# A hybrid decoder block on eight cores: two more rooms in the ring of weights, splits, squares and turns at other places

## The chip, the cores and the metric
One Trainium2 chip (trn2), eight cores, one program on all of them, no traffic between cores. The metric is the device time of the slowest core in microseconds (us). PE is TensorE, DVE VectorE, ACT ScalarE, POOL GpSimd; SP is SyncE, which here only issues transfers.

## What is computed
One layer over 512 tokens of 2048 features, all in float32: a normed input is projected into the inputs of two token mixers (a gated linear recurrence, and an attention with compressed, selected and window branches), both outputs are merged by sigmoid gates, projected, normed and added; then a SwiGLU feed-forward block, normed and added.

```python
xn = rms_norm(h, pre_mix_g)
proj = xn @ w_in
oa = hgrn2_mixer(qa, fa, ia, ga, lb)
ya = (norm(oa) * a_norm_g * silu(ga)) @ w_proj_a
yb = nsa_mixer(qb, kc, vc, ks, vs, kw, vw, nsa_g, ...) @ w_proj_b
mix = (sigmoid(merge_a) * ya + sigmoid(merge_b) * yb) @ w_out
h = h + rms_norm(mix, post_mix_g)
ff = (silu(hn @ w_gate) * (hn @ w_up)) @ w_down
h = h + rms_norm(ff, post_ffn_g)
```

With 512 tokens all eight blocks of the selection are chosen, so selection and window see the same causal set.

## The kernel before
Each core owns 64 tokens, rolled to the end of the sequence, and computes all else for them. What is needed of all tokens (keys, values, forget gates, compression's inputs) every core computes in five rounds, C, F0, F1, K and V. There both operands are split into a rounded high part and the rest (`x_hi`, `x_lo`, `w_hi`, `w_lo`), and three products are summed. What only the own tokens need is a direct float32 product, two units side by side on half of PE's columns.

**The stream.** All weights come as one list of 512 units of 512 KB, `STREAM` (lines 94 to 119), and every engine's program walks this list. In order: the rounds with blocks of own products between their units (qa, sg, ma, qb, mb and compression's w1k, w1v), the blocks mb2 and mb3, then eight units X0 to X7 (x by tokens) with sixteen units I0 to I15 and the blocks pb between them, then pa0 to pa3, o0 to o3, the gate and up blocks g0, u0 to g10, u10, and d0 to d3. "o2 unit 0" below is the first unit of block o2.

**The ring.** SP issues one load for each unit, in order (`load`, line 449). The rooms that a unit can land in are a ring, laid out by hand in `slot_at` and planned ahead of the program (lines 382 to 399): a unit takes the room at the ring's front, and its load waits until PE is done with the unit that had the room last. Where another tensor dies, its bytes are handed back to the ring after the named unit (`handed_back`, line 181), and `until` takes rooms out again. SP waits in order: a load that waits holds up all behind it.

**Splits.** Units of the rounds, of w1k, w1v and X are split: `split_hi` (line 1036) on ACT writes the high part into one of three high rooms at 0, 4 and 8 KB, taken in turn (`n % SPLIT_RING`), and `split_lo` (line 1397) on DVE the rest. They stand in the programs a fixed number of units ahead, X units `X_AHEAD` (line 128).

**Squares.** In round C, x is split as well, tile by tile (`round_x` on ACT, `rest_x` on DVE). Its squares are summed for the norm: POOL squares pairs 0 to 2 and ACT pairs 3 to 7, POOL adds pairs 1 to 3 to pair 0 (`add_squares`, line 494), DVE adds pairs 5 to 7 to pair 4 and then all together (line 1569). PE takes the sums ahead of qa0 unit 5 (line 695).

**Compression.** After w1k and w1v, ACT copies the hidden units out (`take_hidden`), PE turns them (`turn_hidden`, line 677), ACT takes the gelu, PE the second product (`compress_out`), ACT adds its bias.

**Softmax.** Sixteen steps stand at units V7, mb1 4, mb1 6, mb2 0 to 7, mb3 0 to 4: score on PE, maximum on DVE, exponent on ACT, weight on DVE, turn on PE, copy on ACT, values on PE, with a copy of each pair's result on DVE (line 1685). A step's score waits for the exponent of the step before. The keys' splits (`round_keys` on ACT, line 1126, and its rest on DVE, line 1703) stand at the units of `SPLIT_AT` (line 156). The rounding of the recurrence's attention (`PARTS_AT`) stands at mb2 4 to 6 and mb3 1.

Of the kernel before, what the change touches and what calls it, by code (L numbers as in the profile page):

```python
# [21 lines left out]
F32 = mybir.dt.float32  # L22
# [8 lines left out]
P = 128  # L31
# [22 lines left out]
SCRATCH = 4096  # L54
SPLIT_RING = 3
SPLIT_AHEAD = 5
X_AHEAD = 8
SPARE = 3
RAW_BASE = 12 - SPLIT_RING + SPARE
Z_AT = 129.8125  # L60
# [64 lines left out]
SPLIT_NO = {u: n for n, u in enumerate(SPLIT_UNITS)}  # L125


def splits_at(u):

    return [n for n, v in enumerate(SPLIT_UNITS) if n >= 2 and u == max(v - (X_AHEAD if STREAM[v][0] == "X" else SPLIT_AHEAD), SPLIT_UNITS[n - 2])]  # L130

# [21 lines left out]

PARTS = ["cmp0", "cmp1", "q"]

SPLIT_AT = {("V", 4): "k0", ("V", 5): "q", ("V", 6): "k1", ("V", 7): "k2", ("mb1", 5): "k3"}

DECAYED_AT, SIGMOID_AT = ("mb2", 2), [("I", 1), ("I", 3), ("I", 4), ("I", 5)]
PARTS_AT = [("mb2", 4), ("mb2", 5), ("mb2", 6), ("mb3", 1)]
# [8 lines left out]
def hybrid_block(nc, w, x_t, x_tok, x_own, w_gate, vecs, consts, mask, rope_k, pe, w2, b2, g_post, g_postf, out):  # L168
    with ExitStack() as ctx:
# [11 lines left out]
        for reader, places in ((("V", 1), [48, 52, 80, 84]),  # L181
                               (("V", 3), [56, 60, 88, 92]),
                               (("V", 5), [64, 68, 96, 100]),
                               (("V", 7), [72, 76, 104, 108]),
                               (("mb2", 3), [Z_AT + 28]),
                               (("mb3", 0), [Z_AT + 44]),
                               (("mb3", 3), [Z_AT + 32]),
                               (("mb3", 4), [Z_AT + 48, Z_AT + 68, 121]),
                               (("mb3", 6), [Z_AT + 36]),
                               (("mb3", 7), [Z_AT + 40, Z_AT + 72]),  # L190
                               (("X", 0), [Z_AT + 52, Z_AT + 56]),
                               (("X", 7), [0, 4, 8])):
            handed_back[AT[reader]] = list(range(len(slot_at), len(slot_at) + len(places)))
            slot_at += places

        until = {slot_at.index(Z_AT + kb): AT[last_user] for kb, last_user in (
            (28, ("o2", 4)), (32, ("o2", 4)), (36, ("g0", 7)), (40, ("g0", 7)))}
        raw = [at(f"w_raw{r}", [P, UNIT], F32, kb) for r, kb in enumerate(slot_at)]

        low = [at(f"w_lo{r}", [P, UNIT], F32R, kb) for r, kb in enumerate(slot_at)]  # L200
# [1 line left out]
        XH = at("x_hi", [P, DT, T], F32R, 48)  # L202
        XL = at("x_lo", [P, DT, T], F32R, 80)
        XO = at("own_x", [P, DT, OWN], F32, 112)
        YF = [at(f"weighed_x{i}", [P, T], F32, 112 + 2 * i) for i in range(2)]
        GAB = [at(f"merge_gates{j}", [P, T], F32, kb) for j, kb in enumerate((116, 118, Z_AT, Z_AT + 2))]

# [284 lines left out]
        @block.gpsimd  # L492
        def _(pool):
            def add_squares(g):
                if g <= 2:
                    pool.drain()
                    pool.tensor_tensor(XS[:, 2 * g:2 * g + 2, :], XS[:, 2 * g:2 * g + 2, :], XS[:, 2 * g:2 * g + 2, :], ALU.mult)
                    pool.drain()
                else:
                    pool.wait_ge(sq_done, g - 2)  # L500
                if not g:
                    return
                o = pool.tensor_tensor(XS[:, 0:2, :], XS[:, 0:2, :], XS[:, 2 * g:2 * g + 2, :], ALU.add)
                if g == 3:
                    o.then_inc(half_summed, 1)
                else:
                    pool.drain()


            for g in range(8):  # L510
                k = slice(2 * g, 2 * g + 2)
                pool.wait_ge(x_in[g], 16)
                if g == 0:
                    pool.wait_ge(first_x, 16)
                    pool.wait_ge(vec_in, 16)
                gain = vec[:, V_PRE + 2 * g:V_PRE + 2 * g + 2].unsqueeze(2).to_broadcast([P, 2, OWN])
                pool.tensor_tensor(XO[:, k, :], XS[:, k, PAST:T], gain, ALU.mult).then_inc(xo_ready, 1)
                if g <= 2:
                    pool.wait_ge(x_lo, 2 * g + 2)
                    add_squares(g)  # L520
                if g == 4:
                    add_squares(3)

            wait_unit(pool, AT["X", 7])
            pool.dma_start(GP[0:1], g_post).then_inc(gp_in, 16)
            for kb in (28, 32):
                wait_unit(pool, last[slot_at.index(Z_AT + kb)])
            pool.dma_start(XR[:], x_own).then_inc(xr_in, 16)

            pool.wait_ge(m_ready, 4)  # L530
            pool.dma_start(GPF[0:1], g_postf).then_inc(gpf_in, 16)

        @block.tensor
        def _(pe_):
# [111 lines left out]
            def weigh_x(d):  # L646

                u = AT["X", d // 2]
                hi_x, lo_x = whi[SPLIT_NO[u] % SPLIT_RING], low[slot_of[u]]
                wait_split(pe_, u)  # L650
                if d < 2:
                    pe_.wait_ge(past_lo, NT)
                else:
                    pe_.wait_ge(yf_ready, d - 1)
                o = ps[:, d % 2, :]
                for c in range(NT):
                    s = slice((d % 2 * NT + c) * P, (d % 2 * NT + c + 1) * P)
                    mm(o, hi_x[:, s], AH[:, c, :], c == 0, False)
                    mm(o, hi_x[:, s], AL[:, c, :], False, False)
                    done = mm(o, lo_x[:, s], AH[:, c, :], False, c == NT - 1)  # L660
                done.then_inc(unit_done if d % 2 else y_done, 1)
# [29 lines left out]
            def side(name, q, s):  # L691
# [24 lines left out]
                if here == ("F0", 0, 0):  # L716
                    pe_.wait_ge(glog_out, 1)
                    mm(ps[:, 7, 192:240], sum_dup, GL[:], True, True).then_inc(glog_dup, 1)
                if here == ("F0", 6, 0):
                    turn_hidden(0)  # L720
                if here == ("F0", 7, 0):
                    compress_out(0)
                if here == ("F0", 7, 1):
                    pe_.wait_ge(cmp_biased, 1)
                    mm(ps[0:DH, 6, 384:T], rot[0:DH, 0:DH], flat(cmpo[0][:]), True, True).then_inc(crot_done, 1)
                if here == ("F1", 0, 0):
                    turn_hidden(1)
                if here == ("F1", 0, 1):
                    compress_out(1)
                if here == ("F1", 1, 1):  # L730
                    pe_.wait_ge(cmp_biased, 2)
# [85 lines left out]
            def turn_late(n):  # L817
                pe_.wait_ge(late_out, n + 1)
                if n == 1:
                    wait_taken(pe_, OWN_BLOCKS[-1])  # L820
                if n >= 2:
                    pe_.wait_ge(m_ready, n - 1)
                for c in range(4):
                    o = mm(ps[:, 2 + n % 2, c * OWN:(c + 1) * OWN], ob[n % 2][:, c * P:(c + 1) * P], sum_halves, True, True)
                o.then_inc(late_turned, 1)

            def spread_gain(n):
# [46 lines left out]
                mm(ps[0:OWN, 2 + j % 2, :], sum_halves, ob[j % 2][:], True, True).then_inc(d_summed, 1)  # L874

            def all_tokens(u, name, q):
                hi_w, lo_w = whi[SPLIT_NO[u] % SPLIT_RING], low[slot_of[u]]
                rnd = ROUND_NAMES.index(name)
                if (name, q) == ("C", 0):

# [45 lines left out]
                    done.then_inc((even_done, unit_done)[j], 1)  # L926

            def hidden_cmp(u, x, q):
                hi_w, lo_w = whi[SPLIT_NO[u] % SPLIT_RING], low[slot_of[u]]
                wait_split(pe_, u)  # L930
                if q == 0:
                    pe_.wait_ge(parts_lo, PARTS.index("cmp0") + x + 1)
# [96 lines left out]
        def _(act):  # L1029
# [6 lines left out]
            def split_hi(n):  # L1036
                u = SPLIT_UNITS[n]
                r = slot_of[u]
                if n >= SPLIT_RING:

                    act.wait_ge(unit_done, SPLIT_UNITS[n - SPLIT_RING] + 1)
                act.wait_ge(landed[r], 16 * use_of[u])
                act_fn(whi[n % SPLIT_RING][:], raw[r][:], ACT.Copy).then_inc(hi_ready, 1)  # L1043

            def first_unit():

# [149 lines left out]
            def side(name, q):  # L1196
# [6 lines left out]
                    act_fn(lbt[:, 0:2, :], lbt[:, 0:2, :], ACT.Exp).then_inc(lb_exp, 1)  # L1203
                if here in (("o2", 0), ("d0", 4)):
                    load_root()
                if name == "C" and 2 <= q <= 5:
                    for g in ((3,), (4,), (5, 6), (7,))[q - 2]:
                        square_x(g)
                if here == ("qa0", 5):
                    act.wait_ge(sums_done, 1)  # L1210
# [54 lines left out]
                for s in range(2):  # L1265
# [3 lines left out]
                    if k is not None:  # L1269
                        if 0 <= k - TURN_LAG < STEPS:  # L1270
                            take_probs(k - TURN_LAG)
                        if k < STEPS:
                            exponentiate(k)
                if here in SPLIT_AT:
                    what = SPLIT_AT[here]
                    if what == "q":
                        round_queries()
                    else:
                        round_keys(int(what[1]))
# [109 lines left out]
        def _(dve):  # L1389
# [5 lines left out]
                dve.drain()  # L1395

            def split_lo(n):
                r, p = slot_of[SPLIT_UNITS[n]], n % SPLIT_RING
                dve.wait_ge(hi_ready, n + 2)
                tt(low[r][:], raw[r][:], whi[p][:].bitcast(F32), SUB).then_inc(lo_ready, 1)  # L1400

# [143 lines left out]
            def side(name, q):  # L1545
# [23 lines left out]
                if here == ("C", 5):  # L1569

                    for g in (5, 6, 7):
                        dve.wait_ge(sq_done, g - 2)
                        tt(XS[:, 8:10, :], XS[:, 8:10, :], XS[:, 2 * g:2 * g + 2, :], ADD)
                        then()
                    dve.wait_ge(half_summed, 1)
# [102 lines left out]
                for s in range(2):  # L1678
                    k = STEP_AT.get((name, q, s) if s else here)
                    if k is not None:  # L1680
# [6 lines left out]
                            maxima(k)  # L1687
                        if 0 <= k - 1 < STEPS:
                            weigh(k - 1)
                if here in SPLIT_AT:  # L1690
                    what = SPLIT_AT[here]
                    if what == "q":
                        for half in range(2):

# [39 lines left out]
                if name in LATE and q == 3:  # L1734
# [2 lines left out]
                    wait_taken(dve, OWN_BLOCKS[-1])  # L1737
                    if j >= 2:
                        dve.wait_ge(late_turned, j - 1)
                    tt(ob[j % 2][:], GAB[j][:], ps[:, j % 2, :], MUL)  # L1740
                    then()
                    tt(ob[j % 2][:], ob[j % 2][:], GB[j][:], ADD).then_inc(late_out, 1)
                if name[0] == "o" and q == 2 and name != "o0":
                    gain_out(int(name[1]) - 1)
                if here == ("g0", 0):
# [181 lines left out]
```

## Time and profile before

| what | us |
|---|---|
| two runs | 946.7 and 967.23 |
| their median | 956.96 |
| the profiled execution, its own time | 946.83 |
| its span, slowest core (2) | 944.9 |
| spans of the eight cores | 939.0 to 944.9 |
| span of core 0 | 941.1 |

The span runs from the first to the last instruction of the program; the time holds 1.9 us around it. Times in rows count from the span's start. In the slices of the page each digit is a fortieth of the span in tenths of busy time. A row of an engine's timeline gives start, length, engine, line, operation, what it writes and reads, the count, and in brackets the engine's idle time before it and what ended it. Unless a row says otherwise it is of core 2.

### The profile page before, as it was taken

What the parts mean: (1) busy time and instruction counts of PE and PEld (TensorE: products, weight loads), DVE (VectorE), ACT (ScalarE), POOL (GpSimd) and SP (SyncE); (2) the same over time, 40 slices, a digit from 0 to 9 for tenths busy, and PEclk for the clock granted to TensorE, in tenths of its full rate; (3) what the DMA queues carried; (4) which work ended last, traced back from release to release, by engine and by line L of the source; (5) the groups of instructions that cost most, each with busy time, mean ns of one, the idle gap of its engine ahead of it and who ended that gap; (6) DMA issues with size and microseconds to landing.
All of it is one profiled execution on the core that took longest, in us unless ns stands there. A gap on an engine that the chain in (4) does not pass through costs nothing.

```text
span 944.9 us, 11138 instructions; the slowest of 8 cores (939.0 to 944.9 us)
## 1 busy us (share of the span) xinstructions
PE 864.2 (91%) x4371; PEld 449.6 (48%) x4379; DVE 249.9 (26%) x427; ACT 208.9 (22%) x336; POOL 24.2 (3%) x21
## 2 busy tenths in 40 slices
PE   8999999999999999999999999999998777676765
PEld 7767776656666676557763343323332222111110
DVE  4666454233446445641112020000000000000001
ACT  3624352212232124546311230010000001000000
POOL 4500000000000000000000000000000000000000
PEclk8999999999999999999999998878888999999999
DMA  8978556889876899679989999999999999999995
GB/s 249 331 218 260 185 190 206 289 271 292 272 280 223 279 282 339 226 245 341 323 263 327 327 334 327 341 324 343 327 340 330 339 324 343 321 347 318 349 322 196
DMA packets 77347, 277.34 MB, mean 294 GB/s; under 512 B 8976, under 2 KB 9136, under 8 KB 77232
## 3 DMA queue, kind: packets, MB, share of 16 engines
q1 hardware_dynamic: 77152, 276.10, 88.8%
q8 instruction: 35, 0.57, 0.3%
q0 software_dynamic: 144, 0.54, 0.2%
q14 instruction: 16, 0.13, 0.1%
HBM read 275.03 MB, written 0.52 MB: 292 GB/s over the span
## 4 chain that ended last, share of the span: by engine, by line
PE 71%; DMA 25%; ACT 1%; DVE 1%; issue 1%; DVEq 0%; SPq 0%; ACTq 0%
PE ps L536 71%; DMA w_raw<-in_w 25%; PE ps L584 1%; DVEq L1395 0%; ACT probs L1114 0%; DVE y L1815 0%; ACT w_hi L1043 0%; DVE w_lo L1400 0%; DVE negmax L1525 0%; ACT junk L1189 0%; PE ps L765 0%; ACT own_out L1085 0%; PE ps L680 0%; ACT cmp_hidden_by_block L1170 0%; DVE merge_gates L1728 0%
## 5 line engine op out<-in xcount | busy, mean ns | idle before, releaser
L536 PE MATMUL ps<-w_raw,h_gained 128*64 128x512 f32 x704 | 193.9, 686 | 20.8 <-DMA w_raw<-in_w 20.1
L536 PE MATMUL ps<-w_raw,hidden 128*64 128x512 f32 x352 | 95.0, 616 | 40.1 <-DMA w_raw<-in_w 39.1
L536 PEld LDWEIGHTS ps<-w_raw,h_gained 128*64 128x64 f32 x704 | 49.1, 151 | 144.9 <-issue 85.9
L536 PE MATMUL ps<-x_hi,w_hi 128*128 128x512 f32 x256 | 103.4, 408 | 2.8 <-ACT w_hi L1052 2.8
L536 PE MATMUL ps<-w_raw,own_x 128*64 128x512 f32 x448 | 104.5, 600 | 0.1
L1400 DVE TENSOR_TENSOR w_lo<-w_raw,w_hi 128x1024 fp32r<-128x1024 f32 x55 | 70.6, 1288 | 113.8 <-ACT w_hi L1043 113.1
L536 PE MATMUL ps<-x_hi,w_lo 128*128 128x512 f32 x256 | 100.2, 396 | 0.0
L536 PE MATMUL ps<-x_lo,w_hi 128*128 128x512 f32 x256 | 99.8, 394 | 0.0
L1043 ACT ACTIVATE w_hi<-w_raw 128x1024 fp32r<-128x1024 f32 x55 | 58.0, 1056 | 95.4 <-DMA w_raw<-in_w 60.5
L536 PEld LDWEIGHTS ps<-w_raw,hidden 128*64 128x64 f32 x352 | 18.0, 134 | 115.6 <-DMA w_raw<-in_w 95.8
L1771 DVE TENSOR_SCALAR up_out<-ps,rstd_h 128x512 f32<-128x512 f32 x11 | 8.3, 751 | 202.4 <-PE ps L536 202.4
L536 PEld LDWEIGHTS ps<-x_hi,w_hi 128*128 128x128 f32 x256 | 48.9, 192 | 24.2 <-issue 11.0
L536 PEld LDWEIGHTS ps<-x_hi,w_lo 128*128 128x128 f32 x256 | 48.6, 190 | 10.7
L536 PEld LDWEIGHTS ps<-w_raw,own_x 128*64 128x64 f32 x448 | 28.9, 136 | 52.1 <-issue 51.3
L536 PEld LDWEIGHTS ps<-x_lo,w_hi 128*128 128x128 f32 x256 | 48.7, 190 | 9.8
L1355 ACT ACTIVATE own_out<-ps,rstd_h 128x512 f32<-128x512 f32 x11 | 7.6, 687 | 167.3 <-PE ps L536 167.3
L536 PE MATMUL ps<-w_raw,merged 128*64 128x512 f32 x128 | 31.3, 597 | 0.0
L1373 ACT ACTIVATE own_out<-ps 128x512 f32<-128x512 f32 x4 | 2.4, 597 | 129.6 <-PE ps L536 129.6
L1794 DVE TENSOR_TENSOR y<-ps,g_postf 64x512 f32<-64x512 f32 x4 | 2.7, 682 | 103.3 <-ACT junk L1189 103.3
L536 PEld LDWEIGHTS ps<-consts,own_out 128*128 128x128 f32 (+1 forms) x184 | 22.1, 192 | 14.6 <-issue 11.1
L536 PE MATMUL ps<-w_hi,x_hi 128*128 128x512 f32 x64 | 26.9, 421 | 0.0
L536 PE MATMUL ps<-att_hi,w_hi 128*128 128x512 f32 x64 | 25.9, 405 | 0.0
(282 smaller groups left out, 860.4 us busy)
## 6 DMA issues: line engine op xcount, KB each, us to landing
w_raw<-in_w SPq DMA_DIRECT2D x503, 512.0 KB, 17.9
w_raw<-in_x_tok SPq DMA_DIRECT2D x8, 512.0 KB, 9.6
x_in<-in_x_t SPq DMA_DIRECT2D x7, 512.0 KB, 15.0
x_in<-in_x_t SPq DMA_DIRECT2D x2, 256.0 KB, 7.6
w_raw<-in_w SPq DMA_DIRECT2D x2, 256.0 KB, 8.0
cmp_in_k<-cmp_in_k SPq DMA_DIRECT2D x2, 256.0 KB, 5.6
cmp_in_v<-cmp_in_v SPq DMA_DIRECT2D x2, 256.0 KB, 6.5
rope_k<-in_rope_k SPq DMA_DIRECT2D x1, 512.0 KB, 6.3
```

Of the source, the lines that this page charges most:

```text
L536: return nc.tensor.matmul(o, l, r, start=start, stop=stop, skip_group_check=True)
L584: o = nc.tensor.transpose(ps[:, 5, c * P:(c + 1) * P], PB[k % 3][:, c * P:(c + 1) * P], ident)
L1043: act_fn(whi[n % SPLIT_RING][:], raw[r][:], ACT.Copy).then_inc(hi_ready, 1)
L1355: act_fn(og[j % 2][:], ps[:, 4 * (j % 2), :], ACT.Identity, scale=rh[:]).then_inc(gate_out, 1)
L1373: act_fn(ob[j % 2][:], ps[:, j % 2, :], ACT.Copy).then_inc(d_out, 1)
L1400: tt(low[r][:], raw[r][:], whi[p][:].bitcast(F32), SUB).then_inc(lo_ready, 1)
L1771: ts(ou[j % 2][:], ps[:, 4 * (j % 2) + 1, :], rh[:], None, MUL).then_inc(up_out, 1)
L1794: tt(Y[:, j * T:(j + 1) * T], ps[0:OWN, 2 + j % 2, :], GPF[:, j * T:(j + 1) * T], MUL).then_inc(d_gained, 1)
```

## The change
- **Rooms.** Room 8 (the third high room) goes to the ring after V7 instead of X7, and a new room at 8 KB of the second region (the two buffers `own_out`) after I0, until o0 unit 5. To make this possible X units use only the high rooms 0 and 1 in turn (`HI_OF`), and the late outputs go to two buffers `late_out` at 112 KB, where the weighed x was.
- **X units' splits** stand 6 units ahead instead of 8.
- **Keys' splits**: key 2 at V6 with key 1, key 3 at V7; none at mb1 5.
- **Squares**: ACT squares all pairs; POOL waits until all of `x_lo` is written and then does its three adds.
- **Compression**: both turns half a unit later (from F0 6, first half, to its second half; from F1 0, first half, to its second), and the second output from the second half of F1 0 to the first of F1 1.

```diff
-X_AHEAD = 8
+X_AHEAD = 6
...
+HI_OF = [n % SPLIT_RING if STREAM[u][0] != "X" else STREAM[u][1] % 2 for n, u in enumerate(SPLIT_UNITS)]
...
-SPLIT_AT = {("V", 4): "k0", ("V", 5): "q", ("V", 6): "k1", ("V", 7): "k2", ("mb1", 5): "k3"}
+SPLIT_AT = {("V", 4): ["k0"], ("V", 5): ["q"], ("V", 6): ["k1", "k2"], ("V", 7): ["k3"]}
...
-                               (("V", 7), [72, 76, 104, 108]),
+                               (("V", 7), [72, 76, 104, 108, 8]),
...
-                               (("X", 7), [0, 4, 8])):
+                               (("I", 0), [Z_AT + 8]),
+                               (("X", 7), [0, 4])):
...
-            (28, ("o2", 4)), (32, ("o2", 4)), (36, ("g0", 7)), (40, ("g0", 7)))}
+            (28, ("o2", 4)), (32, ("o2", 4)), (36, ("g0", 7)), (40, ("g0", 7)), (8, ("o0", 5)))}
...
+        obl = [at(f"late_out{i}", [P, T], F32, 112 + 2 * i) for i in range(2)]
...
             def add_squares(g):
-                if g <= 2:
-                    pool.drain()
-                    pool.tensor_tensor(XS[:, 2 * g:2 * g + 2, :], XS[:, 2 * g:2 * g + 2, :], XS[:, 2 * g:2 * g + 2, :], ALU.mult)
-                    pool.drain()
-                else:
-                    pool.wait_ge(sq_done, g - 2)
-                if not g:
-                    return
+                pool.wait_ge(sq_done, g + 1)
...
-                if g <= 2:
-                    pool.wait_ge(x_lo, 2 * g + 2)
-                    add_squares(g)
-                if g == 4:
-                    add_squares(3)
+            pool.wait_ge(x_lo, DT)
+            for g in (1, 2, 3):
+                add_squares(g)
...
-                if here == ("F0", 6, 0):
+                if here == ("F0", 6, 1):
                     turn_hidden(0)
...
-                if here == ("F1", 0, 0):
+                if here == ("F1", 0, 1):
                     turn_hidden(1)
-                if here == ("F1", 0, 1):
+                if here == ("F1", 1, 0):
                     compress_out(1)
...
-                    act.wait_ge(unit_done, SPLIT_UNITS[n - SPLIT_RING] + 1)
+                    user = max(v for v in range(n) if HI_OF[v] == HI_OF[n])
+                    act.wait_ge(unit_done, SPLIT_UNITS[user] + 1)
...
-                if name == "C" and 2 <= q <= 5:
-                    for g in ((3,), (4,), (5, 6), (7,))[q - 2]:
+                if name == "C" and 1 <= q <= 5:
+                    for g in ((0,), (1, 2), (3,), (4, 5), (6, 7))[q - 1]:
                         square_x(g)
...
-                        dve.wait_ge(sq_done, g - 2)
+                        dve.wait_ge(sq_done, g + 1)
...
-                    tt(ob[j % 2][:], GAB[j][:], ps[:, j % 2, :], MUL)
-                    then()
-                    tt(ob[j % 2][:], ob[j % 2][:], GB[j][:], ADD).then_inc(late_out, 1)
+                    tt(obl[j % 2][:], GAB[j][:], ps[:, j % 2, :], MUL)
+                    then()
+                    tt(obl[j % 2][:], obl[j % 2][:], GB[j][:], ADD).then_inc(late_out, 1)
```

## Rows read from the trace of the kernel before
**Rows 1.** The page, busy tenths in 40 slices of the span.
```profile
PE   8999999999999999999999999999998777676765
...
DMA  8978556889876899679989999999999999999995
```
**Rows 2.** The chain that ended last, in order of time: start, us, what.
```profile
551.29 150.05 PE ps L536 x601
701.35 20.80 DMA w_raw<-in_w
```
**Rows 3.** Stretches: us, busy time by engine, then granted clock, DMA share, GB/s.
```profile
412.00:480.00 68.00, 67.42 (x496) 48.78 (x492) 10.92 (x14) 29.32 (x41) 0.00 (x0) 1.00 0.99 326
...
484.00:488.00 4.00, 4.00 (x44) 3.30 (x44) 0.00 (x0) 0.80 (x2) 0.68 (x1) 1.00 0.05 22
...
492.00:500.00 8.00, 6.42 (x34) 2.60 (x32) 2.95 (x5) 0.00 (x0) 0.00 (x0) 1.00 1.00 293
500.00:700.00 200.00, 198.79 (x823) 73.96 (x824) 19.27 (x35) 24.14 (x52) 1.03 (x2) 0.85 1.00 333
```
**Rows 4.** SP's queue, 481 to 489 us: its waits, one issue, issue to landing.
```profile
SPq L458 <- PE ps L536: 6.3, 3, 5.3
...
486.16 0.33 SPq L458 DMA_DIRECT2D w_raw<-in_w  x1
...
DMA to landing us min/median/max: 5.8/7.3/9.4
```
**Rows 5.** Timelines of round C; third, one line of POOL (min/median/max ns).
```profile
18.36 2.40 POOL L503 TENSOR_TENSOR x_in<-x_in 128x1024 f32<-128x1024 f32 x1
...
18.56 3.29 DVE L1400 TENSOR_TENSOR w_lo<-w_raw,w_hi 128x1024 fp32r<-128x1024 f32 x1 [2.09 <-ACT w_hi L1043]
...
L503 POOL TENSOR_TENSOR x_in<-x_in x3: 2404/2667/3186, 18.4 to 34.9; 128x1024 f32<-128x1024 f32 x3
...
44.51 1.41 DVE L1415 SCALAR_TENSOR_TENSOR x_lo<-x_in,vecs,x_hi 128x512 fp32r<-128x512 f32 x2
47.56 1.22 DVE L1400 TENSOR_TENSOR w_lo<-w_raw,w_hi 128x1024 fp32r<-128x1024 f32 x1 [1.64 <-ACT w_hi L1043]
...
54.68 0.23 DVE L1580 COPY square_sum_own<-square_sum_x 128x128 f32<-128x128 f32 x1
...
47.43 1.04 ACT L1063 ACTIVATE x_in<-x_in 128x1024 f32<-128x1024 f32 x1
...
57.39 1.05 PE L536 MATMUL ps<-ones,square_sum_x 128*128 128x1 f32 x8
```
**Rows 6.** Core 0, the last of x_lo on DVE and the sums on PE.
```profile
43.14 1.41 DVE L1415 SCALAR_TENSOR_TENSOR x_lo<-x_in,vecs,x_hi 128x512 fp32r<-128x512 f32 x2
...
53.56 1.02 PE L536 MATMUL ps<-ones,square_sum_x 128*128 128x1 f32 x8 [0.23 <-DVE square_sum_own L1580]
```
**Rows 7.** Idle PE and the clock: PE's timeline; stretch 10:18 of core 2, of core 1.
```profile
10.15 2.08 PE L536 MATMUL ps<-x_hi,w_hi 128*128 128x512 f32 x4 [2.85 <-ACT w_hi L1052]
...
493.70 4.51 PE L536 MATMUL ps<-w_raw,oa 128*64 128x512 f32 x20 [1.58 <-DVE oa L1723]
...
10.00:18.00 8.00, 7.85 (x22) 6.20 (x23) 5.82 (x7) 4.20 (x7) 6.29 (x4) 0.61 1.02 339
...
10.00:18.00 8.00, 7.60 (x27) 6.18 (x28) 5.68 (x6) 4.69 (x7) 5.95 (x4) 0.79 1.00 342
```
**Rows 8.** PE's waits, 100 to 140 us (us, times, longest); PE's timeline in the softmax.
```profile
PE ps L680 <- ACT cmp_hidden_by_block L1170: 0.9, 2, 0.5
...
365.20 0.58 PE L536 MATMUL ps<-keys_lo_over_hi,q_hi_first 128*128 128x512 f32 x1 [0.74 <-ACT probs L1114]
...
395.72 0.33 PE L536 MATMUL ps<-probs_cmp_t,v_cmp 32*64 32x64 f32 x4 [1.02 <-DVE ob L1685]
...
397.15 0.58 PE L536 MATMUL ps<-keys_hi_over_lo,q_hi_second 128*128 128x512 f32 x1 [0.49 <-ACT probs L1114]
...
412.89 0.52 PE L584 MATMUL ps<-consts,probs 128*128 128x128 f32 x3 [0.58 <-DVE probs L1535]
```

More of the change, by code:

```diff
@@ L648, in weigh_x @@
                 u = AT["X", d // 2]
-                hi_x, lo_x = whi[SPLIT_NO[u] % SPLIT_RING], low[slot_of[u]]
+                hi_x, lo_x = whi[HI_OF[SPLIT_NO[u]]], low[slot_of[u]]
                 wait_split(pe_, u)
@@ L823, in turn_late @@
                 for c in range(4):
-                    o = mm(ps[:, 2 + n % 2, c * OWN:(c + 1) * OWN], ob[n % 2][:, c * P:(c + 1) * P], sum_halves, True, True)
+                    o = mm(ps[:, 2 + n % 2, c * OWN:(c + 1) * OWN], obl[n % 2][:, c * P:(c + 1) * P], sum_halves, True, True)
                 o.then_inc(late_turned, 1)
@@ L876, in all_tokens @@
             def all_tokens(u, name, q):
-                hi_w, lo_w = whi[SPLIT_NO[u] % SPLIT_RING], low[slot_of[u]]
+                hi_w, lo_w = whi[HI_OF[SPLIT_NO[u]]], low[slot_of[u]]
                 rnd = ROUND_NAMES.index(name)
@@ L928, in hidden_cmp @@
             def hidden_cmp(u, x, q):
-                hi_w, lo_w = whi[SPLIT_NO[u] % SPLIT_RING], low[slot_of[u]]
+                hi_w, lo_w = whi[HI_OF[SPLIT_NO[u]]], low[slot_of[u]]
                 wait_split(pe_, u)
@@ L1039, in split_hi @@
                 if n >= SPLIT_RING:
-                    act.wait_ge(unit_done, SPLIT_UNITS[n - SPLIT_RING] + 1)
+                    user = max(v for v in range(n) if HI_OF[v] == HI_OF[n])
+                    act.wait_ge(unit_done, SPLIT_UNITS[user] + 1)
                 act.wait_ge(landed[r], 16 * use_of[u])
-                act_fn(whi[n % SPLIT_RING][:], raw[r][:], ACT.Copy).then_inc(hi_ready, 1)
+                act_fn(whi[HI_OF[n]][:], raw[r][:], ACT.Copy).then_inc(hi_ready, 1)
             def first_unit():
@@ L1273, in side @@
                             exponentiate(k)
-                if here in SPLIT_AT:
-                    what = SPLIT_AT[here]
+                for what in SPLIT_AT.get(here, []):
                     if what == "q":
@@ L1397, in split_lo @@
             def split_lo(n):
-                r, p = slot_of[SPLIT_UNITS[n]], n % SPLIT_RING
+                r, p = slot_of[SPLIT_UNITS[n]], HI_OF[n]
                 dve.wait_ge(hi_ready, n + 2)
@@ L1689, in side @@
                             weigh(k - 1)
-                if here in SPLIT_AT:
-                    what = SPLIT_AT[here]
+                for what in SPLIT_AT.get(here, []):
                     if what == "q":
```

## The prediction, made before the change was run
> **What bounds the kernel now.** I read the slices of the page first. In the row of PE the first thirty slices stand at 9 and the last ten at 5 to 8; in the row of DMA it is the other way round: holes in the first half, then 9 to the end [rows 1]. So one resource bounds the first part and another the last. The chain of waits says where they change places: PE's matmuls carry it alone for 150.05 us from 551.29, and from 701.35 on each piece is a landing weight tile [rows 2]. From 701 to the end PE is ahead of the weights, so no edit that saves PE time there can move the end. The end is the moment at which the DMA engines began to run without a break, plus the bytes that were left.
>
> So the third view is the table of stretches around the last break [rows 3]. From 412 to 480 us the DMA share is 0.99 at 326 GB/s; from 484 to 488 it is 0.05; from 492 it is 1.00, and from 500 to 700 it is 1.00 at 333 GB/s. That break of about 4 us is the last one. All that happens before it counts only through two numbers: when DMA starts again, and how many weight units are in by then. I call the first the restart.
>
> The waits of SP's queue show what makes the break: between 481 and 489 SP waits for PE 6.3 us, 5.3 of them in one wait, and then issues at 486.16 [rows 4]. By the ring's order this is the load of the third block after the late projections (o2, unit 0), which goes into a room that is handed back when unit 7 of the weighed x (X7) is done, and so do the next three. The earliest of these lands 5.8 us after its issue [rows 4].
>
> **The two rooms.** Before, rooms 0, 4 and 8 are all handed back after X7, and the ring holds 39 rooms by then, so o2 units 0 to 3 wait for X7. After, room 8 is in the ring since V7 and a room in the old output buffer (8 in the second region) since I0: the ring holds 41, and following the loop o2 unit 0 waits for I12 and unit 1 for I13, both done ahead of X7. Two more units are thus issued before the break, and at the restart DMA stands two units further. A unit is 512 KB, at 333 GB/s 1.57 us; two are **3.15 us**. They fit into the 4 us of the break, so DMA doesn't run into PE again. Bounds: nothing, if something else paces DMA there; 4.0 us, the whole break. The later rooms and their end (the output buffer's room is given up after o0 unit 5) fall into the stretch where DMA is full anyway.
>
> **All squares on ScalarE.** Before, POOL squares the first three pairs of x tiles and adds pairs 1 to 3 to pair 0 early, while DVE adds pairs 5 to 7 later. After, ACT squares all pairs: three more instructions of 1.04 us [rows 5]. Two fall into ACT's waits for weights, the third puts off one split by less than its own length, well ahead of that unit's turn on PE; I count nothing, and 1 us if that cover were gone. But POOL now starts its three adds only when DVE has written the last x_lo, at 44.51 + 1.41 = 45.92 [rows 5]. What is queued behind: DVE's last add waits for POOL's third, then come the two instructions that make the sums' input, and PE waits for these ahead of the sums at 57.39 with the rest of qa0 and the whole round C queued behind it.
>
> The rows show that POOL and DVE don't work side by side here. POOL's add of 18.36 takes 2.40 us; DVE's split that begins at 18.56 takes 3.29 us, against 1.22 for the same one at 47.56: it stands still until POOL is through [rows 5]. So I add both: from 45.92 three POOL adds (7.20 us) and DVE's work from 47.56 to 54.91 (7.35 us) give 60.5. PE is at its sums at 57.39: a wait of **+3.1 us**. Bounds: nothing, if the adds run side by side (POOL would end at 53.1 and DVE some 2 us later); and 5.5 us with POOL's longest add, 3.19 us [rows 5], for each of the three. I take 3.1, which goes by the rows nearest in shape. On core 0, which starts earlier, PE waits at its sums already [rows 6]; there the same addition (44.55 + 14.55 = 59.1 against 53.56) gives 5.5 us, from an earlier end (941.1 us), so it doesn't become the slowest.
>
> The Trainium skill (SBUF — State Buffer, section Who interferes with whom) has this as a rule that speaks against the edit: a DVE instruction with two inputs in SBUF and a POOL instruction that reads SBUF shut each other out for a whole instruction, whichever comes first. By it POOL's adds and DVE's adds exclude each other as the split and the add of the rows do, and the wait is the 3.1 us above; by the durations alone it would be none. The trace agrees where it has the pair (3.29 against 1.22 us).
>
> **The clock after that wait.** At the start PE is idle for 2.85 us and then runs at a mean granted clock of 0.61 from 10 to 18 us on core 2 (part of the time at the lower of its two levels), which loses 0.39 of 8 us = 3.1 us; on core 1, 0.79 and 1.7 us [rows 7]. After the idle 1.58 us ahead of 493.70 the clock stays at 1.00 [rows 3, 7]. A wait of 3.1 us is nearer to the first. I take **+1.7 us**, between nothing and 3.4.
>
> **Compression's turns.** PE waits twice, 0.9 us in all, for ACT's copy of the hidden units [rows 8]. The turns move half a round unit later, behind 12 more matmuls, and the copy is late by no more than 0.5 us each time: **-0.9 us**, bounds nothing and -0.9. The second output moves on by half a unit too, so its bias comes after ACT's sigmoids, still ahead of the turn that needs it. If that cover were gone it costs up to the 0.9 again.
>
> **Keys' splits.** The fourth key's split leaves mb1, where it holds up the softmax: PE waits 0.74 us for the exponent at 365.20 [rows 8]. It goes to V7, and the third to V6, where neither ACT nor DVE has a softmax step yet; V7 has one key as before. **-0.7 us**, bounds nothing and -0.7.
>
> **X units' splits.** Asked for 6 units ahead instead of 8, X0's split moves from mb3 unit 0 to unit 2, X1's from unit 5 to unit 7. At unit 0 the split takes 1.22 us of DVE [rows 5], and PE waits 1.02 and 0.49 us for what is behind it [rows 8]: -1.5. At unit 2 it stands behind the last part of the attention's rounding and ahead of the next maximum: +1.2. X1's split goes to a place where no softmax step is left: the 0.58 us ahead of 412.89 go [rows 8]. Together **-0.9 us**, bounds -2.1 and +1.1. The X units now use two high rooms in turn; each waits for the X unit two before, which is done a whole X unit and its followers earlier: nothing.
>
> **The sum.** The restart moves by +3.1 + 1.7 - 0.9 - 0.7 - 0.9 = +2.3 us, and DMA is 3.15 us further: -0.9 us. The profiled execution took 946.83 us (span 944.9 and 1.9 around it): **945.9 us**. The median of the runs shown, 956.96, is of two that lie 20.5 us apart, and the profiled one is beside the lower.
>
> **Rivals.** (B) The wait doesn't come. For it: the adds' times are rough on POOL, and DVE alone was done 2.5 us early. Against it: the pair of rows 5 is one of four alike in the first 40 us. The restart then moves by -2.5, the gain is 5.7 us: 941.2. (C) The rooms give nothing, because the eight cores share what feeds them and the break only moves. For it: all cores run dry at about the same time. Against it: 0.05 in the break is idle, not slow. 946.83 + 2.3 = 949.1, no change that can be told. (D) Slower: the wait at the sums is the long one, 5.5 us, as every POOL add first waits for a DVE instruction, and the lower clock lasts as on core 2 (3.1 us): the restart moves by 8.6 - 2.5 = +6.1, against 3.15: 949.8 us. It decides from a wait whose cost with the clock is over 5.7 us. For it: POOL's adds before have a median of 2.67 and a longest of 3.19. Against it: these longer ones contain DVE's time, which the sum has already.
>
> **How the numbers follow.** The forecast has 0.40, B 0.27, C 0.13, D 0.20. The likeliest case's own range is 942 to 949. The range for 8 in 10 goes from 938.5 (B, with the whole break won and a few tenths of a per cent of scatter) past D to 956, half way to the higher of the two runs shown. Two per cent, about what a measurement of this kernel can tell from no change, is 19 us. The best that the terms allow is 4.0 of the break and 2.5 of restart, the worst is +6 to +9: all cases lie within it, and only scatter between runs lies outside. Faster 0.03, within 0.93, slower 0.04.
>
> **What would show it.** In the profile of the changed kernel: PE waits some 3 us for DVE's own-token sum at about 57 to 60 us, with POOL's three adds between 46 and 56 and DVE's adds stretched beside them, and the granted clock falls right after; no waits for compression's copy; no waits at 365 and 412, a longer one at the maximum after X0's split; the DMA break before the restart down to a quarter or half, and o2's units 0 and 1 issued ahead of X7's end. A span that is unchanged with the break at its old length would prove C, a span of 939 without a wait at the sums B. The whole is wrong if DMA has a break after 500 us, for then the end doesn't hang on the restart.

## The result and the profile after

The changed kernel took 959.47 us (median of 22 executions), the kernel before 947.87 (21). The ratio on record is 1.0067, with a 95% interval of 1.0035 to 1.0099: it leaves out the slow executions, seven of the 22 and five of the 21, but still counts six of the 13 that lie between 958.6 and 962.7 us, while the other nine lie between 947.2 and 951.8 (median 949.6, 0.3% above the 947.1 of before). So it is slower by a little, where 945.9 and no change were forecast; the median lies outside the range given. The profiled execution, 950.55 us with a span of 948.6 on core 0, is one of the nine. In each of the 13 one or two pairs of cores take 953 to 961 us; none of them left a trace, so why stays open.

The slices of the changed kernel's page, against [rows 1]:

```profile
PE   8989999999999999989999999998777777777675
...
DMA  8966547889887799769989999999999999999994
```

The shape is the same: PE bounds the first part, DMA the rest. The slice that holds the last break in DMA, the 21st, shows 8 in both, so the break has to be looked at in finer stretches. The chain that ended last on core 0 (start, us, what), against [rows 2]; from 637 us on most of it is landing weight tiles, before (core 2) from 701.35:

```profile
29.66 17.96 DMA w_raw<-in_w
47.70 1.07 ACT w_hi L1040
48.79 1.51 DVE w_lo L1396
50.30 3.35 DVEq L1391
53.73 3.25 DVE x_in L1569
57.06 1.23 DVE x_in L1569
58.36 1.23 DVE x_in L1572
60.82 66.55 PE ps L532 x340
...
637.24 19.33 DMA w_raw<-in_w
```

From 48.79 to 60.82 it runs over DVE alone: a split, the adds, and 3.35 us put down to DVE's queue and to no instruction. The timelines of core 0 in round C, against [rows 5, 6]: POOL, DVE, PE.

```profile
46.82 9.09 POOL L501 TENSOR_TENSOR x_in<-x_in 128x1024 f32<-128x1024 f32 x3 [13.73 <-DVE x_lo L1411]
...
45.33 1.41 DVE L1411 SCALAR_TENSOR_TENSOR x_lo<-x_in,vecs,x_hi 128x512 fp32r<-128x512 f32 x2
48.79 1.51 DVE L1396 TENSOR_TENSOR w_lo<-w_raw,w_hi 128x1024 fp32r<-128x1024 f32 x1 [2.06 <-ACT w_hi L1040]
50.23 8.06 DVE L1569 TENSOR_TENSOR x_in<-x_in 128x1024 f32<-128x1024 f32 x3
58.36 1.23 DVE L1572 TENSOR_TENSOR x_in<-x_in 128x1024 f32<-128x1024 f32 x1
...
60.44 0.23 DVE L1576 COPY square_sum_own<-square_sum_x 128x128 f32<-128x128 f32 x1
...
55.14 1.08 PE L532 MATMUL ps<-w_raw,own_x 128*64 128x512 f32 x4
60.82 1.40 PE L532 MATMUL ps<-ones,square_sum_x 128*128 128x1 f32 x8 [4.60 <-DVE square_sum_own L1576]
...
62.58 1.97 PE L532 MATMUL ps<-w_raw,own_x 128*64 128x512 f32 x4
...
67.21 0.63 PE L532 MATMUL ps<-x_hi,w_hi 128*128 128x512 f32 x1
...
68.57 0.39 PE L532 MATMUL ps<-x_lo,w_hi 128*128 128x512 f32 x1
```

POOL begins at the end of x_lo, as predicted, and the three adds of each engine take turns: 2.69 us for each of DVE's, 3.03 for each of POOL's. PE waits 4.60 us. What follows is to be read in the lengths of the matmuls: the same four own products take 1.08 us ahead of the wait and 1.97 behind it, and the round's matmuls 0.63 us up to 68 and 0.39 after. That is the lower of the two clock levels, for 7 us. The stretches (columns as in [rows 3, 7]), core 0 and then core 2:

```profile
58.00:66.00 8.00, 5.18 (x18) 3.30 (x19) 5.99 (x13) 1.21 (x2) 0.00 (x0) 0.71 0.42 157
...
410.00:425.00 15.00, 15.00 (x138) 9.16 (x137) 5.82 (x16) 5.38 (x11) 0.00 (x0) 0.90 0.68 217
...
484.00:488.00 4.00, 4.00 (x40) 3.33 (x37) 0.00 (x0) 0.41 (x1) 0.00 (x0) 1.00 1.05 343
488.00:492.00 4.00, 4.00 (x27) 3.14 (x27) 0.00 (x0) 1.28 (x2) 0.32 (x1) 1.00 0.70 283
492.00:496.00 4.00, 4.00 (x38) 2.29 (x36) 0.98 (x5) 1.54 (x10) 0.36 (x1) 1.00 0.63 197
...
500.00:700.00 200.00, 185.38 (x850) 67.45 (x844) 20.65 (x37) 24.15 (x52) 1.03 (x2) 0.98 1.00 332
...
56.00:64.00 8.00, 6.86 (x21) 4.69 (x22) 4.46 (x11) 1.21 (x2) 0.00 (x0) 0.50 0.51 182
...
410.00:425.00 15.00, 15.00 (x142) 9.83 (x140) 4.10 (x12) 6.30 (x11) 0.00 (x0) 1.00 0.92 311
```

The break in DMA, 4 us at a share of 0.05 on core 2 of before [rows 3], is on core 0 now 8 us at 0.70 and 0.63, so 2.7 us of standing; after 500 there is none. Core for core the gain is smaller than these rows suggest: from 14 us ahead of X7's end to 9 us behind it DMA stood for 4.1 us on the mean of the cores before and for 2.2 after, and on core 0 for 2.8 in both (worked out from the DMA records of each core). Core 0's clock falls a second time after 410 us, core 2's doesn't. SP's queue from 481 to 493 us, against [rows 4], and the first loads behind X7:

```profile
SPq L463 <- PE ps L532: 11.5, 4, 5.4
...
491.40 0.80 SPq L463 DMA_DIRECT2D w_raw<-in_w  x2
```

By the ring's order these two are o2's units 2 and 3; units 0 and 1 went out at 484.8 and 485.7, as I12 and I13 ended. PE's timeline of core 0 in the softmax, against [rows 8]; between 100 and 140 us PE waits for nothing any more:

```profile
407.24 0.33 PE L532 MATMUL ps<-probs_cmp_t,v_cmp 32*64 32x64 f32 x4 [1.94 <-DVE ob L1681]
408.65 0.38 PE L532 MATMUL ps<-mask_bf,ident_bf 128*128 128x512 bf16 x1 [0.46 <-ACT probs L1111]
```

The waits at 365 and 412 us are gone, and the longer one came where X0's split now stands.

**Where the time went, stage by stage.** The end of a unit is the moment at which PE signals it. Each figure is the mean over the eight cores of the profiled execution, worked out from each core's trace, in us: A from the end of the last x_lo to that of the sums' input, B PE's wait ahead of the sums, C from the sums' start to the end of unit C7, D from there to F1 unit 7, E from V7 to mb3 unit 7, F from there to X7, G from X7 to the end, and the span. (From F1 unit 7 to V7 it is 152.13 in every kernel.)

| kernel | A | B | C | D | E | F | G | span |
|---|---|---|---|---|---|---|---|---|
| before | 9.25 | 0.03 | 10.15 | 139.12 | 57.49 | 69.83 | 457.82 | 941.9 |
| after | 13.92 | 3.98 | 13.39 | 137.79 | 56.51 | 69.82 | 455.39 | 944.0 |
| old squares | 9.40 | 0.01 | 10.15 | 137.81 | 57.32 | 69.83 | 454.78 | 937.4 |
| only squares | 13.92 | 4.38 | 13.39 | 139.11 | 57.50 | 69.83 | 459.29 | 949.8 |
| only rooms | 9.26 | 0.06 | 10.15 | 139.12 | 57.50 | 71.73 | 455.27 | 940.9 |
| rooms, 6 ahead | 9.38 | 0.00 | 10.15 | 139.13 | 57.55 | 69.82 | 455.33 | 939.1 |
| one room, 6 ahead | 9.19 | 0.00 | 10.15 | 139.12 | 57.23 | 69.82 | 456.88 | 940.6 |
| adds on DVE | 13.19 | 3.03 | 12.99 | 137.81 | 57.08 | 69.83 | 455.51 | 943.0 |
| adds early | 7.39 | 0.40 | 10.34 | 137.80 | 56.77 | 69.83 | 453.95 | 935.1 |
| wait filled, 8 | 13.95 | 1.65 | 11.49 | 137.80 | 57.23 | 69.83 | 456.35 | 943.2 |
| wait filled, 18 | 13.91 | 0.53 | 10.94 | 137.79 | 57.66 | 69.83 | 455.52 | 942.5 |
| adds early, X0 late | 7.51 | 0.39 | 10.14 | 137.79 | 55.43 | 69.83 | 454.98 | 934.5 |

From before to after X7 ends 4.5 us later: the sums begin 3.6 later (the wait of 4.0, less 0.4 by which these cores came earlier), C adds 3.2, D takes off 1.3 and E 1.0. G takes off 2.4, and the end is 2.1 us later. Between the sums and C7's end the granted clock is 0.70 to 0.85 on the eight cores of the changed kernel and 1.00 on all eight of before: what C adds is the lower clock.

### The profile page after: what moved, and what is told of

It reads as the page before. It is cut to its first block, busy times and chain, and to the rows that moved or that the text cites. A ratio compares the mean times of both kernels' runs of the same rounds, so it can differ in the third digit from the quotient of the medians.

```text
span 948.6 us, 11144 instructions; the slowest of 8 cores (940.6 to 948.6 us)
## 1 busy us (share of the span) xinstructions
PE 850.1 (90%) x4379; PEld 442.9 (47%) x4379; DVE 247.5 (26%) x427; ACT 211.3 (22%) x339; POOL 16.9 (2%) x18
## 4 chain that ended last, share of the span: by engine, by line
PE 63%; DMA 33%; DVE 2%; ACT 1%; DVEq 1%; issue 0%; SPq 0%; ACTq 0%
PE ps L532 62%; DMA w_raw<-in_w 32%; DMA x_in<-in_x_t 1%; PE ps L580 1%; DVEq L1391 1%; DVE x_in L1569 0%; DVE y L1810 0%; SPq L463 0%; ACT probs L1111 0%; DVE w_lo L1396 0%; DVE x_in L1572 0%; ACT junk L1186 0%; ACT w_hi L1040 0%; PE ps L761 0%; DVE merge_gates L1723 0%
## 5 line engine op out<-in xcount | busy, mean ns | idle before, releaser
L532 PE MATMUL ps<-w_raw,h_gained 128*64 128x512 f32 x704 | 179.4, 625 | 38.1 <-DMA w_raw<-in_w 37.6
L532 PEld LDWEIGHTS ps<-w_raw,h_gained 128*64 128x64 f32 x704 | 42.8, 139 | 156.0 <-DMA w_raw<-in_w 91.5
L1396 DVE TENSOR_TENSOR w_lo<-w_raw,w_hi 128x1024 fp32r<-128x1024 f32 x55 | 67.3, 1229 | 111.2 <-ACT w_hi L1040 110.6
L532 PE MATMUL ps<-att_lo,w_hi 128*128 128x512 f32 x64 | 25.1, 393 | 0.0
```

Source lines behind the costliest of these rows:

```text
L532: return nc.tensor.matmul(o, l, r, start=start, stop=stop, skip_group_check=True)
```

## The experiments

The theory after the result: the whole loss is the place of POOL's adds (columns B and C), and all other edits gain. The rivals: the rooms give nothing and G fell for another reason; the splits or turns cost something; the squares on ACT do.

**The old squares in the changed kernel, and the squares alone in the kernel before.** The first run puts back all of the old squares (shown without the parts on POOL's squares, ACT and DVE), the second makes nothing but their edit:

```diff
...
-            pool.wait_ge(x_lo, DT)
-            for g in (1, 2, 3):
-                add_squares(g)
+                if g <= 2:
+                    pool.wait_ge(x_lo, 2 * g + 2)
+                    add_squares(g)
+                if g == 4:
+                    add_squares(3)
...
```

> The changed kernel with the squares as before (POOL squares pairs 0 to 2 and adds pairs 1 to 3 early, ACT squares pairs 3 to 7); rooms, splits and compression's turns stay changed. Theory: the loss lies wholly in the squares (a wait at the sums, 4.0 us on the mean of the cores, and a lower clock after it, 3.2 us more up to the end of unit C7), and the other edits gain what their traces show (2.5 us from the end of C7 to that of X7, 2.5 us from there to the end). Then PE doesn't wait at the sums, C7 ends 10.2 us after they begin, X7 ends about 416 us after C7, the end is 455.4 us after X7, and the time is 5 us below the kernel before: 942, ratio 0.995. Rival: the shorter rest after X7 (455.4 against 457.8 us) is no work of the rooms, but comes of reaching X7 later; then the rest is 457.8 again and the time 944.5, ratio 0.9975. Second rival: the edits of splits or turns cost something elsewhere; then X7 ends 418 us or more after C7 and the time is that of the kernel before.

> The kernel before with the edit of the squares alone. Theory: POOL's three adds and DVE's exclude each other, so the sums' input is ready 13.9 us after the last x_lo on every core (before 8.9 to 9.6), PE waits 4 us there and the clock takes 3 us more after it; C7 to X7 stays at 418.6 us and X7 to the end at 457.8; the time is 6 to 7 us above the kernel before: 953.5, ratio 1.007. Rival: the later restart is given back by the transfers, as DMA goes on filling rooms while PE waits at 60 us; then X7 to the end falls by some us, and the time is within 2 us of the kernel before.

Measured: 942.62 us, ratio 0.9952 (0.9939 to 0.9965), and 954.02 us, ratio 1.0069 (1.0055 to 1.0082). Both theories hold in A, B, C and F, and in the times. All that the change does beside the squares gains 4.5 us, and the squares alone lose 6.5 by the ratio (7.9 by the mean span of the one execution profiled). G in the second run is 459.29, not below 457.82: what PE loses at 60 us isn't given back by transfers. One point missed: with the old squares E is 57.32, so the softmax gained 0.2 us there, not 1; from 395 to 425 us the granted clock is 0.94 on all eight cores there, 1.00 before.

**The rooms.** First alone, then with the 6 units ahead, then one room of the two.

```diff
...
+                               (("V", 7), [72, 76, 104, 108, 8]),
...
+                               (("I", 0), [Z_AT + 8]),
...
+            ... (8, ("o0", 5)))}
...
```

> The kernel before with the rooms alone (and what makes them possible: X units in two high rooms, the late outputs in buffers of their own); splits, squares and turns stay where they were. Theory: o2's units 0 and 1 are issued ahead of X7's end, X7 to the end falls from 457.8 to about 455.3 us, all else is unchanged, and the time is 2.5 us below the kernel before: 944.5, ratio 0.9975. Rival: the eight cores share what feeds them, so the two units only move the break; X7 to the end stays at 457.8 and the ratio is 1.000.

Measured: 946.12 us, ratio 0.9986 (0.9976 to 0.9996). G fell as the theory has it, but F rose by 1.9 us, so less was won than expected. PE's and ACT's waits of core 2 from 410 to 490 us show it:

```profile
PE ps L541 <- ACT weighed_x L1162: 1.8, 1, 1.8
...
ACT w_hi L1049 <- PE ps L541: 7.7, 1, 7.7
```

ACT stood 7.7 us for a high room, of which the X units now have two, and its copies of the weighed x queued behind it.

> The kernel before with the rooms and the 6 units in place of 8, nothing else. With the rooms alone, PE waited 1.8 us for ACT's weighed x at 469 us, and mb3 unit 7 to X7 took 71.7 us in place of 69.8. Theory: with two high rooms and 8 units ahead, ACT waits in order for a high room (7.7 us) and the copies of the weighed x queue behind it; with 6 units ahead it doesn't, mb3 unit 7 to X7 is 69.8 us again, X7 to the end 455.3, V7 to mb3 unit 7 falls by up to 0.9 (the split leaves mb3 unit 0); the time is 2.5 to 3.5 us below the kernel before: 944.2, ratio 0.997. Rival: the wait comes from the ring or from the copies' own order; then mb3 unit 7 to X7 stays at 71.7 and the ratio at 0.9986.

> The kernel before with 6 units ahead and one of the two rooms only (room 8 after unit V7; the room in the old output buffer isn't handed over). Theory: each room that the ring has more puts DMA one unit further at the restart, 1.3 to 1.6 us; X7 to the end takes 456.5 us, half way between 457.8 (none) and 455.3 (both), and the time is 945.2, ratio 0.998. Rival: one unit issued ahead of the break is enough to restart DMA as early as two; then X7 to the end is 455.3 and the ratio that of both rooms (0.996).

Measured: 943.80 us, ratio 0.9963 (0.9950 to 0.9976), F 69.82 again; and for one room 946.00 us, ratio 0.9986 (0.9975 to 0.9996), G 456.88. So 8 to 6 units ahead isn't there for the softmax alone: the rooms need it. And with one room G falls by 0.9 us, with both by 2.5. As G lies between 453.95 and 456.35 among kernels with both rooms, and the two intervals of the ratio touch, one room is probably worth less, but how much isn't shown, nor is the rival firmly out. E is 57.55 on the mean with the splits at 6 units ahead, as before, but that hides two cases: 56.44 on cores 0 and 4, whose clock stayed at 1.00 from 395 to 425 us, and 57.4 to 58.1 on the six whose clock was 0.94 there.

**POOL's share.** The three adds on DVE in place of POOL:

```diff
...
-                    dve.wait_ge(half_summed, 1)
+                    for g in (1, 2, 3):
+                        tt(XS[:, 0:2, :], XS[:, 0:2, :], XS[:, 2 * g:2 * g + 2, :], ADD)
+                        then()
```

> The changed kernel without POOL's three adds: DVE does them itself, behind its own three and ahead of the last. Theory: in the changed kernel POOL's adds and DVE's exclude each other, so POOL takes no time off DVE; three adds of 1.23 us on DVE in place of POOL's three of 2.2 make the sums' input ready 11 to 12.8 us after the last x_lo (13.9 in the changed kernel, 9.3 before), DVE's adds take 1.27 us each again in place of 2.69, PE waits about 2 us in place of 4.0, and the time is 1 to 3 us below the changed kernel's lower runs: 947, ratio to the kernel before 1.000. Rival: the adds are slow for another reason (their operands, ACT's squares beside them), POOL and DVE do work side by side; then six adds of 2.69 us on DVE alone make it over 18 us after the last x_lo, PE waits 8 us, and the time is 953 or more.

Measured: 948.71 us, ratio 1.0039 (0.9998 to 1.0081; not told apart from no change); six of its ten executions lie between 946.7 and 948.8. DVE's timeline on core 0:

```profile
45.68 3.83 DVE L1557 TENSOR_TENSOR x_in<-x_in 128x1024 f32<-128x1024 f32 x3
49.58 3.83 DVE L1560 TENSOR_TENSOR x_in<-x_in 128x1024 f32<-128x1024 f32 x3
```

Without POOL each add takes 1.28 us (a third of 3.83), so nothing but POOL made it 2.69. The rival is out. Six adds in a row on one engine are ready 13.19 us after x_lo, sooner than three on each of two (13.92); the wait fell by 1.0 us, half of what was expected, as DVE waits 1.5 to 2.6 us for its split's input ahead of the adds.

**The adds early.**

```diff
-            pool.wait_ge(x_lo, DT)
-            for g in (1, 2, 3):
-                add_squares(g)
+                if g in (4, 5, 6):
+                    add_squares(g - 3)
```

> The changed kernel, with POOL's three adds moved ahead of its multiplications for x tiles 10 to 15 (each add still waits for its own pair's square), so that they lie at about 20 to 35 us and not behind the last x_lo. ACT squares all pairs, as in the changed kernel. Theory: what costs is the place of the adds, not the squares on ACT; the sums' input is ready 9 to 10 us after the last x_lo as before, PE waits there less than 0.5 us, the clock stays, and the time is 5 us below the kernel before: 942, ratio 0.995, like the variant with the old squares. Rival: the squares on ACT themselves delay the splits that PE needs in round C, or early adds shut out DVE's splits; then unit C7 ends later than in the kernel before by the difference, and the time is 944 or more.

Measured: 941.85 us, ratio 0.9946 (0.9932 to 0.9960). The gain came, but the adds lie later than expected, as they wait for ACT's squares. POOL, DVE and PE on core 0:

```profile
36.25 2.70 POOL L501 TENSOR_TENSOR x_in<-x_in 128x1024 f32<-128x1024 f32 x1 [14.01 <-ACT x_in L1059]
...
40.25 2.83 POOL L501 TENSOR_TENSOR x_in<-x_in 128x1024 f32<-128x1024 f32 x1
...
43.85 2.41 POOL L501 TENSOR_TENSOR x_in<-x_in 128x1024 f32<-128x1024 f32 x1
...
39.95 3.67 DVE L1410 SCALAR_TENSOR_TENSOR x_lo<-x_in,vecs,x_hi 128x512 fp32r<-128x512 f32 x2
43.92 3.42 DVE L1395 TENSOR_TENSOR w_lo<-w_raw,w_hi 128x1024 fp32r<-128x1024 f32 x1 [0.29 <-ACT w_hi L1039]
...
56.21 1.02 PE L531 MATMUL ps<-ones,square_sum_x 128*128 128x1 f32 x8 [1.21 <-DVE square_sum_own L1575]
```

They still shut out DVE (two x_lo take 3.67 us, a split 3.42), and the last x_lo is later by 1.6 us on the mean (46.40 against 44.76). But that work has slack there, and behind the last x_lo DVE has only its own adds left: A falls to 7.39. The squares on ACT cost nothing that shows; their gain over the old squares is within the intervals.

**The clock behind the wait.** Matmuls whose result nobody uses, in the place of the wait:

```diff
+                    for _ in range(FILL):
+                        mm(ps[:, 6, :], XH[:, 0, 0:P], XH[:, 1, :], True, True)
                     pe_.wait_ge(ssum_ready, 2)
```

> The changed kernel with eight matmuls of 512 columns (x with itself, into a bank that nobody reads until C7) on PE ahead of its wait for the sums' input: 4.2 us of work whose result is not used, in the place of the wait. Theory: the 3.2 us that PE loses after the sums (C7 ends 13.4 us after they begin, against 10.15 in the kernel before) come from the idle PE and the lower clock behind it; with the wait filled, C7 ends 10.2 us after the sums begin, on cores with a wait under 4.2 us the sums begin up to 2 us later, and the time is 2 to 3 us below the changed kernel's: 947, ratio to the kernel before 1.000. Rival: what is lost behind the sums is a wait of another kind (the norm's chain of ACT and DVE behind the sums, which starts late as well); then C7 still ends 13 us or more after the sums begin, and the time is that of the changed kernel or more.

> The changed kernel with 18 of the unused matmuls in place of 8. Eight of them filled only 2.1 us (0.24 us each beside one another); PE still waited 1.65 us on the mean, and the 5 cores that waited 1.6 us or more still lost 1.6 to 3.2 us of clock, the 3 that waited 1.1 us or less lost nothing. Theory: idle PE is what lowers the clock; 18 of them fill 4.3 us, hardly a core waits over 1 us, and C7 ends 10.2 us after the sums begin on nearly all cores; X7 ends 3 us earlier than in the changed kernel, and the ratio to the kernel before is 0.999 to 1.001. Rival: what is lost behind the sums follows from their lateness, and the three cores were chance; then C7 still ends 11.5 us or more after the sums begin on the mean.

Measured: 949.19 us, ratio 1.0011 (1.0000 to 1.0022), and 946.64 us, ratio 0.9997 (0.9986 to 1.0008). Eight fill 2.1 us and not 4.2, a misjudged length. PE's timeline with eight, cores 1 and 6:

```profile
55.47 2.11 PE L533 MATMUL ps<-x_hi 128*128 128x512 f32 x8
58.65 1.05 PE L533 MATMUL ps<-ones,square_sum_x 128*128 128x1 f32 x8 [1.08 <-DVE square_sum_own L1579]
...
59.97 1.05 PE L533 MATMUL ps<-ones,square_sum_x 128*128 128x1 f32 x8 [1.62 <-DVE square_sum_own L1579]
```

Both begin their sums late. Core 1 ends C7 10.17 us after them, core 6 11.76. With eighteen, cores 0, 2, 3 and 6 wait 0.2 us or less and take 10.0 to 10.2; cores 1, 4, 5 and 7 wait 0.88 to 1.10 and take 11.7 to 11.8, so "nearly all" missed. The granted clock between the sums and C7's end is 1.00 on the first four and 0.85 or 0.86 on the others. The norm's chain starts as late in all of them, so the rival is out: the loss goes with PE's idle time. The sums begin at 58.6 on the mean, as in the changed kernel (58.9), and C7 ends 2.7 us earlier than there.

**X0's split behind the softmax**, on top of the adds early:

```diff
-    ... max(v - (X_AHEAD if STREAM[v][0] == "X" else SPLIT_AHEAD), SPLIT_UNITS[n - 2])]
+    ... max(v - (3 if STREAM[v] == ("X", 0) else X_AHEAD if STREAM[v][0] == "X" else SPLIT_AHEAD), SPLIT_UNITS[n - 2])]
```

> The changed kernel with POOL's adds early (as in the run above with adds early), and X0's split alone moved from mb3 unit 2 to mb3 unit 5, behind the last softmax step. Theory: X0's split (1.06 us on ACT, 1.23 on DVE) stands between a step's copy on DVE and PE, which waits 1.94 us for it, and on some cores the clock falls after this wait, which gives the other 1.6 us back; with the split behind the softmax, V7 to mb3 unit 7 takes 54 to 55 us on all cores (57.5 before, 55.94 or 57.3 in the changed kernel) and X7 ends 414 to 415 us after C7. The time is 1.5 to 2.5 us below the run with adds early: 940, ratio to the kernel before 0.992. Rival: the wait has its cause in the rounding of the attention at mb3 unit 1, or the split comes too late for unit X0 at its new place; then V7 to mb3 unit 7 stays at 55.9 to 57.5, or PE waits at X0, and the time is 942 or more.

Measured: 940.47 us, ratio 0.9932 (0.9918 to 0.9946), the best of all: it beats the kernel before by 0.7%. PE's timeline, core 2:

```profile
398.51 0.33 PE L531 MATMUL ps<-probs_cmp_t,v_cmp 32*64 32x64 f32 x4 [0.81 <-DVE ob L1680]
399.94 0.58 PE L531 MATMUL ps<-keys_hi_over_lo,q_hi_second 128*128 128x512 f32 x1 [0.49 <-ACT probs L1110]
...
408.43 0.63 PE L579 MATMUL ps<-consts,probs 128*128 128x128 f32 x4 [0.58 <-DVE probs L1530]
```

The wait of 1.94 us is 0.81 again and E is 55.42 to 55.46 on all eight cores, where the changed kernel has 55.9 on some and 57.4 to 57.5 on others: without the long wait no core's clock falls. The gain, 1.4 us, is a little under the one expected, since 0.81 us of the wait stayed.

## Why the prediction missed

**What bounds the kernel** held: no break after 500 us, and the end is the restart plus the bytes left.

**The wait, +3.1.** The mechanism held on every core, and the sum nearly: 14.55 us after x_lo forecast, 13.89 to 13.94 measured. By the Trainium skill (SBUF — State Buffer, section Who interferes with whom) a VectorE instruction with two inputs in SBUF contends with a GpSimd instruction that reads SBUF, and the ports they share are an exclusive lock. The trace agrees: VectorE's add took 2.69 us beside POOL and 1.28 without. The wait was sized too small because PE's side of it came from core 2, whose PE was the latest at its sums (11.5 us after x_lo; the mean of before is 10.6, and in the changed kernel it would have been 10.1 without the wait). Measured: 2.0 to 5.7, mean 4.0. And core 0, set aside as one that starts early, started late this time (C4 ended at 41.8 us, 38.9 before) and became the slowest, with its full 4.6.

**The clock, +1.7: the step that failed.** It cost 3.2 us on the mean (1.6 to 4.0 by core). The prediction put the wait nearer to core 2's start, which had lost 3.1 us, and yet took 1.7, half of its bound; after the wait the clock fell on all eight cores, and the two runs that fill the wait tie it to the idle time. With this term at 3.2 and the wait at 4.0 the same sum gives +1.5, which is 948.4 us, on the slow side. By the line that the prediction drew for D, a wait that costs over 5.7 us together with the clock, D is the case that came: 4.0 + 3.2 on the mean. Its 949.8 also came nearest to the profiled execution, by its low clock (3.1 on core 0) rather than its wait of 5.5.

**The upper end of the range, 956, failed as well.** It stood half way to the higher of the two runs shown of before, and what lies outside was called scatter. The sum set right, 948.4, comes within 1.2 us of the lower nine executions' median, 949.6, but the median of all, 959.47, comes from the 13 at 958.6 or more. No term of the sum covers those 11 us. None of the five executions with the squares alone, which have the same wait, took so long; the cause stays open.

**Compression, -0.9:** -1.33 in each kernel that has it, and no change in those that don't. The idle time in the rows counts from the end of a matmul of 0.28 us, while its successors follow every 0.12; so by these rows each of the two waits cost 0.16 us of overlap beside what the row shows. That is an estimate, and would be 0.3 of the 0.4 us more; the rest is not told apart.

**Keys and X units, -1.6:** the waits went as foretold, the one behind X0's split came as 1.94 us. On five cores 1.6 us was won, as forecast, 1.05 by the X units alone (56.44 against 57.49, with the rooms and 6 units ahead) and 0.5 more with the keys (55.94). On cores 0, 1 and 3 the clock fell after the 1.94 us and took nearly all of it. That a moved wait can grow long enough to cost clock was no term of the sum.

**The rooms, -3.15:** -2.4. The two units did go out ahead of X7's end, but the time in which DMA stood fell from 4.1 to 2.2 us on the mean, by 1.9 and not by 3.15; why isn't shown. Rival C is refuted: G is at most 456.35 in the nine kernels with both rooms, and 457.82 and 459.29 in the two with neither. That X units in two high rooms cost "nothing" held only together with the 6 units ahead; alone they cost 1.9.

## What to carry to other kernels

When an edit moves work of GpSimd behind a point, ask what VectorE has to do there: adds that exclude each other are a sum and no overlap, so the helper belongs where VectorE has slack. Price a new wait of TensorE twice, once for the wait and once for the clock after it, and take both from the mean of the cores and not from the slowest one, which changes from execution to execution. Of a bundle of edits, take each out by itself: here four gained 4.5 us and the fifth gave 6.5 back. And where two runs of one kernel lie 20 us apart, a range for the median has to hold both.

## What the runs showed of the hardware

The price of idle TensorE isn't in proportion to it. Ahead of the sums, over all kernels above, of the cores that waited 0.86 to 1.54 us some lost 1.6 us of clock behind it and some none; where the wait was 1.6 to 5.7 us, every core lost between 1.6 and 4.0, and a longer wait didn't regularly cost more (3.67 us cost 1.6 on core 3 of the changed kernel, 4.21 cost 3.95 on core 2). The same wait of 1.94 us in the softmax lowered the clock on three cores of the changed kernel and left it on five (1.00 from 395 to 425 us); with the rooms and 6 units ahead it fell on six, with the old squares on all eight.

GpSimd's add of two 128x1024 tiles took 2.4 to 3.4 us over the eight cores in the run with adds early, VectorE's 1.28 alone. The Trainium skill (GPSIMD Engine Reference, section 4.1 Engine selection) puts GpSimd at about twice the time for two inputs; the trace agrees, though each of these times may hold a wait for DVE.
